# The first norm's scale ahead of its shift, the shift carried through the projection as a bias

**Profile.** One profiled execution on the slowest core, in us unless ns is written; L12 is line 12 of the kernel. 1 busy time (PEld: TensorE's weight loads), 2 busy tenths in 40 slices (PEclk: granted clock), 3 DMA queues, 4 the chain that ended last, 5 costly groups with the idle time before them and its releaser, 6 DMA issues.

```text
span 1071.0 us, 16359 instructions; the slowest of 8 cores (1062.6 to 1071.0 us)
## 1 busy us (share of the span) xinstructions
PE 991.4 (93%) x6333; PEld 668.4 (62%) x6333; DVE 816.3 (76%) x1383; ACT 589.8 (55%) x843; POOL 150.2 (14%) x254
## 2 busy tenths in 40 slices
PE   0578989999999999999997999999999999999988
PEld 0235668888888885867885654455555555555543
DVE  7284486779998787787652578798888888888877
ACT  1141247777786756222223554477777777777762
POOL 3242322122222200012324200000000000000000
PEclk9985999999999999999997898799999999999998
DMA  8999999897898876855758999999999999999991
GB/s 270 333 331 325 297 340 300 273 326 272 290 297 304 274 278 224 248 190 159 231 206 264 307 336 329 343 314 339 331 331 339 323 342 329 329 340 325 341 332 72
DMA packets 88076, 314.17 MB, mean 293 GB/s; under 512 B 12008, under 2 KB 12472, under 8 KB 87152
## 3 DMA queue, kind: packets, MB, share of 16 engines
q1 hardware_dynamic: 54112, 191.61, 53.9%
q0 software_dynamic: 33568, 121.27, 34.4%
q10 hardware_dynamic: 320, 0.26, 0.1%
HBM read 311.72 MB, written 1.38 MB: 292 GB/s over the span
## 4 chain that ended last, share of the span: by engine, by line
PE 69%; DMA 15%; DVE 10%; ACT 3%; issue 2%; POOL 0%; ACTq 0%; DVEq 0%; POOLq 0%
PE psb L724 12%; PE psb L725 11%; PE psb L1369 9%; PE psb L1371 9%; PE psb L1370 9%; DMA adr<-ada 7%; PE psb L439 7%; DVE wlo L411 5%; DMA rawr<-wst 4%; ACT whi L405 2%; DMA rawx<-wst 2%; PE psb L939 2%; PE psb L1435 1%; PE psb L1041 1%; PE psb L1342 1%
## 5 line engine op out<-in xcount | busy, mean ns | idle before, releaser
L411 DVE TENSOR_TENSOR wlo<-raw,whi 128x1024 fp32r<-128x1024 f32 x95 | 115.3, 1221 | 58.7 <-ACT whi L405 56.2
L439 PE MATMUL psb<-adr,scT 128*32 128x512 f32 x768 | 107.8, 664 | 52.3 <-DMA adr<-ada 47.1
L424 POOL DMA_DIRECT2D adr<-ada x192 | 102.1, 538 | 368.9 <-PE psb L439 332.1
L405 ACT ACTIVATE whi<-raw 128x1024 fp32r<-128x1024 f32 x95 | 100.1, 1058 | 63.5 <-DMA raw<-wst 31.0
L411 DVE TENSOR_TENSOR wlo<-rawx,whi 128x1024 fp32r<-128x1024 f32 x100 | 117.9, 1221 | 10.2 <-ACT whi L405 10.0
L724 PE MATMUL psb<-xhi,whi 128*128 128x256 f32 x400 | 122.1, 305 | 0.0
L725 PE MATMUL psb<-xlo,whi 128*128 128x264 f32 x400 | 114.2, 286 | 0.0
L725 PE MATMUL psb<-xhi,whi 128*128 128x264 f32 x400 | 113.8, 285 | 0.0
L725 PE MATMUL psb<-xhi,wlo 128*128 128x264 f32 x400 | 113.8, 284 | 0.0
L724 PE MATMUL psb<-xhi,wlo 128*128 128x256 f32 x400 | 112.8, 282 | 0.0
L724 PE MATMUL psb<-xlo,whi 128*128 128x256 f32 x400 | 112.6, 282 | 0.0
(11 more groups left out here) (322 smaller groups left out, 1953.8 us busy)
## 6 DMA issues: line engine op xcount, KB each, us to landing
adr<-ada POOLq DMA_DIRECT2D x192, 512.0 KB, 10.0
rawx<-wst SPq DMA_DIRECT2D x100, 512.0 KB, 18.7
raw<-wst SPq DMA_DIRECT2D x95, 512.0 KB, 8.4
rawr<-wst SPq DMA_DIRECT2D x68, 512.0 KB, 18.2
rawp<-wst SPq DMA_DIRECT2D x36, 512.0 KB, 18.4
rawn<-wst SPq DMA_DIRECT2D x24, 512.0 KB, 18.3
rawm<-wst SPq DMA_DIRECT2D x24, 512.0 KB, 18.3
xrow<-x SPq DMA_DIRECT2D x4, 1024.0 KB, 18.6
```

What stands on the lines that cost most here:

```text
L405: nc.scalar.activation(whi[W_SLOT[g]][:, :], raw[RAW_SLOT[g]][:, :], ACT.Copy).then_inc(S("w_hi"), 1)
L411: nc.vector.tensor_tensor(wlo[W_SLOT[g]][:, :], raw[RAW_SLOT[g]][:, :], whi[W_SLOT[g]][:, :].bitcast(F32), ALU.subtract).then_inc(S("w_lo" ...
L424: e.dma_start(adr[ADA_SLOT[n]][:, :, :].rearrange("p k n -> p (k n)"), a["ada"][n]).then_inc(S(f"adr{ADA_SLOT[n]}"), 16)
L439: mm = nc.tensor.matmul(ps[4][32 * j:32 * j + 32, :], scT[:, k, c0:c0 + 32], adr[ADA_SLOT[n + j // 2]][:, j % 2, :], start=k < 4 and m <= ...
```

**Timings so far.**

| what | before |
|---|---|
| time, median of 3 | 1076.28 us (1075.78 to 1078.35) |
| span of the profiled execution | 1071.0 us |
| TensorE busy | 991.4 us (93%) |
| VectorE busy | 816.3 us (76%) |
| ScalarE busy | 589.8 us (55%) |
| HBM moved | 314.17 MB, mean 293 GB/s |
| TensorE waits for `adr` blocks, 0 to 200 us | 47.1 us in 15 waits |

**Task.**

```python
mod = (jax.nn.silu(c) @ w_ada + b_ada).reshape(bsz, N_MOD, 1, D_MODEL)     # w_ada is 2048 x 12288
shift1, scale1, gate1, shift2, scale2, gate2 = (mod[:, i] for i in range(N_MOD))
h = _layer_norm(x) * (1 + scale1) + shift1          # 512 prompt rows and 8 sample rows per core
proj = h @ w_in                                     # q, k, v, forget logits, u
q, k, v, f_logit, u = jnp.split(proj, cuts, axis=-1)
att = attend(q, k, v, log_sigmoid(f_logit + b_f))
ssm, h_re, h_im = _s5(u, h0, ...)                   # a linear recurrence over the rows
mix = jnp.concatenate([att, ssm], axis=-1) @ w_o
x = _layer_norm(ALPHA * x + (1 + gate1) * mix, ln1_g, ln1_b)
h2 = _layer_norm(x) * (1 + scale2) + shift2
m = jnp.square(jax.nn.relu(h2 @ w_up)) @ w_down
x = _layer_norm(ALPHA * x + (1 + gate2) * m, ln2_g, ln2_b)
```

**Modification.** The first norm's four scale groups are loaded first, then the four shift groups, then eight more blocks that hold the k half of `w_in` for heads 4 to 7. The normalised x is only scaled; shift1 enters as two more moving columns (prompt, sample) of each projection from tile 4 on, whose product is a bias added when PSUM is read. The first four tiles are now key heads, computed without the shift; their bias comes from the eight more blocks multiplied by the shift (`bK`) and is added later (`k_shift`). Eight pairs stand ahead of the first slot, 28 lie in slots 0 to 11, and the other 56, with all 32 state-space pairs, lie in slots 12 to 33. The split u is written straight from PSUM and has two buffers.

```diff
-KINDS = "uuukkufukukukukkk"
+KINDS = "kkkkuuufuukuukukk"
+KHEAD = [4, 5, 6, 7, 0, 1, 2, 3]
-ADA_ORDER = [0, 4, 1, 5, 2, 6, 3, 7] + list(range(8, 24))
+ADA_ORDER = [4, 5, 6, 7, 0, 1, 2, 3, 24] + list(range(8, 24))
-ADA1 = 8
+ADA1 = 9
+KB = 8
-EARLY_AT = [40, 46, 52]
+BEFORE = 8
+ADA_EARLY = [(0, 2), (0, 5), (0, 7), (1, 2), (1, 5), (1, 7), (2, 2), (2, 5)]
+ADA_EARLY += [(g, k8) for g in range(3, 8) for k8 in (3, 7)] + [(8, 1), (8, 3), (8, 6), (9, 0), (9, 2), (9, 4)]
+ADA_EARLY += [(10, 1), (10, 4), (10, 7), (11, 2)]
-    for slots, n, per in ((range(EARLY, Q0 - 1), 56, 2), (range(Q1 + 1, Q1 + 9), 8, 1)):
+    for slots, n, per in ((range(12, Q0 - 1), 56, 2), (range(Q1 + 1, Q1 + 9), 8, 1)):
-for _g in list(range(2 * EARLY, Q0)) + [9, 17, 22, 28]:
+PAIR0 = 12
+for _n in range(GP):
+    _g = PAIR0 + _n * (Q0 - PAIR0) // GP
...
+                if m == KB:
+                    mm = nc.tensor.matmul(ps[4][32 * j:32 * j + 2, :], modT[:, k, :],
+                                          adr[ADA_SLOT[n + j // 2]][:, j % 2, :], start=k < 4, stop=k >= KC - 4)
+                    continue
...
         def modulate_high(e, j):
             for k in range(4 * j, 4 * j + 4):
-                nc.scalar.activation(xhi[:, k, :], xv[:, k, :], ACT.Copy).then_inc(S("m_hi"), 1)
+                nc.scalar.activation(xhi[:, k, 0:SEQ], xv[:, k, 0:SEQ], ACT.Copy,
+                                     scale=modT[:, KC + k, 0:1]).then_inc(S("m_hi"), 1)
...
+        def shift_high(e, i):
+            e.wait_ge(S("ada_m"), 6 + 2 * i)
+            ks = slice(8 * i, 8 * i + 8)
+            nc.scalar.activation(xhi[:, ks, NR_:], modT[:, ks, :], ACT.Copy).then_inc(S("sh_hi"), 1)
...
         def proj_mm(e, c, s, between):
+            if c == FIRST_U:
+                e.wait_ge(S("sh_lo"), s + 1)
+            width = HALF[1] + 2 if c >= FIRST_U else HALF[1]
-                    mm = nc.tensor.matmul(ps[b + 1][:, 0:HALF[1]], w, x[:, k, HALF[0]:], start=st, stop=en)
+                    mm = nc.tensor.matmul(ps[b + 1][:, 0:width], w, x[:, k, HALF[0]:HALF[0] + width], start=st,
+                                          stop=en)
...
+        def u_low(e, k):
+            for i, s in enumerate((s0, s1, s2)):
+                cs = slice(256 * i, min(256 * i + 256, NR_))
+                ins = V.scalar_tensor_tensor(ulo[k % 2][:, cs], s, b[:, i // 2:i // 2 + 1],
+                                             uhi[k % 2][:, cs].bitcast(F32), ALU.add, ALU.subtract)
...
+        def k_shift(e, i):
+            nc.scalar.activation(kT[:, h, 0:SEQ], kT[:, h, 0:SEQ], ACT.Identity, bias=bK[:, i, 0:1])
+            nc.scalar.activation(kT[:, h, SEQ:], kT[:, h, SEQ:], ACT.Identity, bias=bK[:, i, 1:2])
...
+        def q_sums(e):
+            V.tensor_scalar(qsum[:, 0:NO], ident[0:QR, 0:NO], ident[0:QR, OWN:OWN + 1], None, ALU.add)
...
+                if s == 7:
+                    own(V.tensor_tensor(v, v, vm8[:, 0:7].unsqueeze(1).unsqueeze(3).to_broadcast([P, 2 * GP, 7, 4]),
+                                        ALU.mult))
```

More of the change, by code:

```diff
@@ L33 @@
 O0 = SEQ - NO
+NX = NR_ + 2
+QR = NX - O0
 HALF = (256, NR_ - 256)
@@ L66 @@
 EARLY = 3
-TILES = [(c, s) for s in range(2) for c in range(EARLY)] + [(c, s) for c in range(EARLY, 17) for s in range(2)]
+FIRST_U = 4
+TILES = [(c, s) for s in range(2) for c in range(EARLY)] + [(3, 0), (3, 1), (4, 0), (5, 0), (4, 1), (5, 1)]
+TILES += [(c, s) for c in range(6, 17) for s in range(2)]
 def tile_slot(c, s):
@@ L434, in ada_mm @@
             c0 = CPAD - 2 * max(0, m - ADA1)
+            if q == 0 and m == KB:
+                e.wait_ge(S("ada_m"), KB)
             for x in (n, n + 1):
@@ L458, in ada_sum @@
                 e.wait_ge(S("ada_m"), m)
+            if m == 3:
+                e.wait_ge(S("D_pre"), 1)
             if m < ADA1:
@@ L534, in keep_rows, with modulate_high @@
                                      ps[q].rearrange("p (k n) -> p k n", n=P), ACT.Copy).then_inc(S("x_val"), 1)
-        def modulate(e, j):
+        def modulate_high(e, j):
             e.wait_ge(S("x_val"), 17)
-            e.wait_ge(S("ada_m"), 2 * j + 2)
+            e.wait_ge(S("ada_m"), j + 1)
             for k in range(4 * j, 4 * j + 4):
[L541 to L544, removed]
+                nc.scalar.activation(xhi[:, k, 0:SEQ], xv[:, k, 0:SEQ], ACT.Copy,
+                                     scale=modT[:, KC + k, 0:1]).then_inc(S("m_hi"), 1)
@@ L621, in ssm_gain, with page_offs @@
             ins.then_inc(S("gain"), 1)
+        def page_offs(e):
+            e.wait_ge(S("totl"), 1)
+            e.wait_ge(S("ada_m"), 3)
+            nc.tensor.matmul(ps[5][0:PAGES, 64:64 + H], later, totl[:, :], start=True, stop=True).then_inc(S("offs"), 1)
         def gain_spread(e):
+            tile_out(e, 2)
             e.wait_ge(S("gain"), 1)
@@ L652, in ssm_in_matrix, with ssm_powers @@
                 S("Bb"), 1)
[L654 to L659, removed]
+        def ssm_powers(e, own, xs):
+            if xs[0] == 1:
+                V.tensor_copy(LP[:, 0, 0, :], COS)
+                V.tensor_scalar(LP[:, 0, 1, :], SIN, -1.0, None, ALU.mult)
+                own(V.tensor_copy(LP[:, 0, 2, :], SIN))
+            for x in xs:
                 p = EXPS[x - 1]
@@ L731, in proj_src, with proj_bias, bias_keep @@
             b = proj_bank(c)
-            return psb[:, b, 0:HALF[0]], psb[:, b + 1, 0:HALF[1]]
+            return psb[:, b, 0:HALF[0]], psb[:, b + 1, 0:HALF[0]], psb[:, b + 1, HALF[0]:HALF[1]]
+        def proj_bias(c):
+            b = proj_bank(c)
+            return psb[:, b + 1, HALF[1]:HALF[1] + 2]
+        def bias_keep(e, c):
+            n = sum(x >= FIRST_U and x != FT_[0] for x in range(c + 1))
+            nc.scalar.activation(bcol[:, :], proj_bias(c), ACT.Copy).then_inc(S("b_col"), 1)
+            e.wait_ge(S("b_col"), n)
@@ L734, in proj_done, with u_high @@
         def proj_done(e, c):
             e.wait_ge(S("w_used"), tile_slot(c, 1) + 1)
-        def u_out(e, c):
+        def u_high(e, k):
+            c = UT[k]
             proj_done(e, c)
[L740 to L747, removed]
+            if k == 0:
+                e.wait_ge(S("ada_used"), 8 * KB + 4)
+            elif k == 1:
+                e.wait_ge(S("ada_t"), ADA1)
+            else:
+                e.wait_ge(S("u_row"), 4 * k - 4)
+            bias_keep(e, c)
+            for i, s in enumerate(proj_src(c)):
+                ins = nc.scalar.activation(uhi[k % 2][:, 256 * i:min(256 * i + 256, NR_)], s, ACT.Identity,
+                                           bias=bcol[:, i // 2:i // 2 + 1])
+            ins.then_inc(S("u_hi"), 1)
@@ new lines, in u_low @@
+        def u_low(e, k):
+            c = UT[k]
+            e.wait_ge(S("u_hi"), k + 1)
+            b = proj_bias(c)
+            s0, s1, s2 = proj_src(c)
+            for i, s in enumerate((s0, s1, s2)):
+                cs = slice(256 * i, min(256 * i + 256, NR_))
+                ins = V.scalar_tensor_tensor(ulo[k % 2][:, cs], s, b[:, i // 2:i // 2 + 1],
+                                             uhi[k % 2][:, cs].bitcast(F32), ALU.add, ALU.subtract)
+            ins.then_inc(S("u_sp"), 1)
+            V.tensor_scalar(uown[:, 7 - k, 0:NO], s1[:, O0 - 256:], b[:, 0:1], None, ALU.add)
+            V.tensor_scalar(uown[:, 7 - k, NO:], s2, b[:, 1:2], None, ALU.add).then_inc(S("uf_ev"), 1)
@@ L753, in f_take @@
             e.wait_ge(S("small_in"), 80)
-            s0, s1 = proj_src(c)
-            V.tensor_scalar(lg[:, 0:HALF[0]], s0[0:H, :], bfc[:, 0:1], None, ALU.add)
-            V.tensor_scalar(lg[:, HALF[0]:], s1[0:H, :], bfc[:, 0:1], None, ALU.add).then_inc(S("uf_ev"), 1)
+            e.wait_ge(S("dk_st"), 16)
+            b = proj_bias(c)
+            for i, s in enumerate(proj_src(c)):
+                ins = V.tensor_scalar(lg[:, 256 * i:min(256 * i + 256, NR_)], s[0:H, :], bfc[:, 0:1],
+                                      b[0:H, i // 2:i // 2 + 1], ALU.add, ALU.add)
+            ins.then_inc(S("uf_ev"), 1)
         def f_plus(e, own):
@@ L797, in copy_out @@
             proj_done(e, c)
-            s0, s1 = proj_src(c)
-            nc.scalar.activation(dst[:, 0:HALF[0]], s0, ACT.Copy)
-            nc.scalar.activation(dst[:, HALF[0]:], s1, ACT.Copy).then_inc(S("kv_ev"), 1)
+            src = proj_src(c)
+            if c >= FIRST_U:
+                bias_keep(e, c)
+            for i, s in enumerate(src):
+                cs = slice(256 * i, min(256 * i + 256, NR_))
+                if c >= FIRST_U:
+                    ins = nc.scalar.activation(dst[:, cs], s, ACT.Identity, bias=bcol[:, i // 2:i // 2 + 1])
+                else:
+                    ins = nc.scalar.activation(dst[:, cs], s, ACT.Copy)
+            ins.then_inc(S("kv_ev"), 1)
         def k_out(e, c):
@@ L875, in q_turn @@
             for b in range(4):
-                mm = nc.tensor.transpose(ps[7][:, b * OWN:b * OWN + OWN], qrow[:, b * P:b * P + P], ident[0:OWN, 0:OWN])
```

(140 more changed lines are left out.)

141 lines of the change are left out of this document (69 added, 72 removed).

**Forecast.** Conditioning-matrix transfers bind until the first state-space pair near 160 us, then VectorE for 228 us, so the last pair ends near 390 us instead of 400, about 10 us earlier: 1066 us, 8 in 10 between 1054 and 1076.

**Effect.** Slower: a run takes 1.8% more time than it did.

The changed kernel took 1096.45 us, the kernel before 1075.83 us in the same series of runs: ratio 1.0183, 95% interval 1.0163 to 1.0204, slower by some 20 us. The eight cores now spread over 15 us (1079.6 to 1094.6 us in the profiled execution), against 8 us before (1062.6 to 1071.0 us).

What follows compares the result with a forecast made beforehand.

Steps and rivals of the forecast that it cites:

- The first projection near 54 us: Start of the kernel: with eight pairs and the normalised rows ahead, the first projection matmul moves from 102.37 to near 54 us.
- The first state-space pair near 160 us, by counting bytes at full rate: Up to slot 12: some 49 MB at 325 to 340 GB/s, about 150 us, with startup about 160; before, 169.3 us.
- the last pair was to end near 390 us: End of the state-space pairs: the last one ends near 390 us instead of 400, about 10 us earlier.
- VectorE binds from there, 228 us at 93% busy: From the first state-space pair, 32 pairs in 22 slots: VectorE has 212 us of work, 228 us at 93%.
- The 93%: State-space stretch: the busy share VectorE was said to have reached before, used to turn 212 us of work into 228.
- TensorE's own work was priced at 200 us for 22 slots: The 22 slots with the state-space pairs: TensorE would need about 200 us, less than VectorE's 228 us.
- The transfers had been put at 208 us: The 22 slots with the state-space pairs: transfers would need about 208 us, less than VectorE's 228 us.
- The added blocks' transfer, 12 us, and their matmuls, 4 us off the limit: Eight further blocks: 4.2 MB, 12 us of transfer already counted in the 160 us; matmuls add 4 us off the limit.
- The way to the other side, 1081 us: Slots 0 to 33: TensorE waits in order on interleaved blocks, pairs start no earlier, end later; 1081 us, slower 0.08.
- Later stages just shift: Stages after the state-space pairs: they only move in time with what lies ahead; no change of their own.

**Why the prediction was wrong.**

It forecast 1066 us, between 1054 and 1076, with 0.80 on faster; the kernel took 1096.45 us against 1075.83 us before, ratio 1.0183 (1.0163 to 1.0204).

**The main cause.** The change starts the projections 45.6 us earlier, but most of that was TensorE's own work, moved behind the start, and the idle time that was saved comes back: the change puts 56 pairs of conditioning blocks and 31 state-space pairs into slots 12 to 32 (before: 38 and 24), where TensorE waits in turn for blocks and for ScalarE. The table has the mean of the eight cores in us. "Lower clock" is busy time multiplied by what was missing from the full granted clock, an estimate from the trace; "work" is the rest. "Waits off" is the changed kernel with the blocks of slots 12 to 33 transferred by half, u's tiles 2 to 6 read one slot later and the shift's columns made earlier.

```
                       before    after   waits off
ahead of slot 0         101.3     55.7      55.6
   idle                  45.5     31.1      31.2
   lower clock           12.2      3.1       2.9
   work                  43.7     21.5      21.4
slot 0 to slot 33       289.8    353.1     333.4
   idle                   3.5     25.0      11.8
   lower clock            2.5     12.4       7.8
   work                 283.8    315.8     313.8
start of slot 33        391.1    408.9     389.0
```

Ahead of slot 0 the change gains 14 us of idle time and 9 us of lower clock. Behind it, it pays 21 us of idle time, 10 us of lower clock and 10 us of work that is new and not only moved: 18 us lost at the start of slot 33, and nearly nothing behind that. Two waits make the idle time of slots 12 to 32, on the profiled core 16.7 us where there had been none: for late blocks (8.8 us in 9 waits) and for ScalarE's copy of a pair out of PSUM (7.8 us in 4), which stands in its queue behind the reading of a u tile that TensorE has not finished. With u's tiles read one slot later alone the ratio stayed at 1.0173; with half-sized blocks in those slots alone it was 1.0125; with both, and the shift's columns made earlier (alone worth nothing, 1.0186), it was 1.0048, and slot 33 began at 389.0 us, 2 us ahead of the kernel before. So the waits are up to 14 us of the 20 us lost (0.0135 of 1076 us; by the intervals some 9 to 20 us). That is an upper bound, as half-sized blocks leave the transfers at a share of 0.63 to 0.68 there, more slack than better timing of whole blocks could make.

**The first projection near 54 us: right.** It ran at 57.1 us on the profiled core and at 54.4 to 56.6 us on the others. But TensorE's idle time ahead of it only fell from 47.0 to 33.0 us on the profiled cores: of the 21 pairs of blocks that stood there 13 went behind it, and their matmuls with them. The gain to be had there was 14 us of idle time and some 9 us of lower clock, not 45 (the prediction says 40; its own two starts, 102.4 and 54 us, are 48 apart). The prediction never made this sum, and it would have asked for slots 0 to 33 without a new wait.

**The first state-space pair near 160 us, by counting bytes at full rate: the step that failed.** It came at 197.6 us on the profiled core, and at 188.4 to 197.4 us on the others. In the prediction's own sum this term is the whole miss: the last pair was to end near 390 us, 10 us earlier than before, and its last matmul started at 419.1 us, 22 us later than before. Of the 37.6 us, about 3 lie ahead of slot 0, 28 in slots 0 to 11, and 6 in slot 12, where the pairs start. Slots 0 to 11 took 134 us, from 57.1 to 191.2 us, where the prediction had 106 us of transfers and no price for TensorE. But TensorE was busy for 121.7 us of them: 113 us of work at the full clock, more than the 106 us, and some 9 us for a granted clock of 0.83 in slots 0 to 2 and 0.86 in slots 10 and 11. Idle time is the other 12.4 us, 6.7 of it ahead of slot 10, for the low part of the shift's columns, which VectorE made behind other work of its queue. The transfers did not run at full rate either: their share was 0.82, because the added blocks hold the ring until slot 10 can use them; the queue stood still for 22.6 us, and from 175 to 180 us 3 GB/s moved. That gap was no cause on its own: with the later blocks laid into the ring's buffers in another order the queue's longest stop was 13.7 us, and the ratio was 1.0171.

**VectorE binds from there, 228 us at 93% busy: wrong in its mechanism, right in its number by luck.** The pairs did take 221.5 us (197.6 to 419.1 us), but with three quarters of the trees' levels left out the changed kernel stayed at 1.0178, and the kernel before at 0.9999, and with every tree in place and the waits off slots 12 to 32 shrank from 224.7 to 205.3 us. High busy time of an engine that runs ahead is no bound. The 93% is not in the trace either: the busy times of VectorE's groups of instructions, which overlap, add up to some 188 us from 200 to 400 us, but the engine was busy for 173.0 us, 86%:

```profile
200.00:400.00 200.00, 200.00 (x1599) 164.52 (x1598) 172.98 (x396) 143.22 (x275) 41.38 (x79) 1.00 0.85 286
```

TensorE's own work was priced at 200 us for 22 slots, 9.1 us a slot; with the waits taken away it measured (205.3 - 2.8) / 21, 9.6 us a slot. The transfers had been put at 208 us, 9.5 us a slot. The prediction then took the largest of the loads for the time. With loads this equal both waits appeared, and each filled the time when the other was taken away. That the rings (two weight blocks, seven conditioning blocks) are too short to lend time from slot to slot is an argument; longer rings were not tried.

**The added blocks' transfer, 12 us, and their matmuls, 4 us off the limit: one harmless, one not.** With these transfers cut to a sixteenth the kernel was no faster (1.0210). Their 32 matmuls took 5.0 us (1.89 + 3 x 1.04 us), some 3.8 us of it at the full clock, as priced; but they are on the limit, as TensorE is full in those slots. They are part of the 10 us of new work. The larger part was not priced at all: the same 1584 projection matmuls up to slot 33, counted from each start to the next, took 204.7 us at the full clock after and 197.8 us before. What makes that was not tried; the changed kernel goes from one kind of matmul to another 189 times up to slot 33, the kernel before 143 times. None of this new work was taken away alone. With the waits off it is still there, slot 33 begins 2 us early all the same, and the spans averaged over the eight cores and the runs are 1069.6 us against 1068.8 us before; so the 5 us that 1.0048 leaves on the slowest core can't be put down to it, and stay open.

**The way to the other side, 1081 us: the right mechanism, too cheap.** It named in-order waits on interleaved blocks while transfers, VectorE and TensorE are near full, with 0.08 on slower. It had the pairs begin as late as before; they began 28 us later, and the time came out at 1096 us. It did not name the second wait, for ScalarE's copy.

**Later stages just shift: right.** From slot 33 to the end 677.1 us before, 678.7 us after.

The Trainium skill, DMA: Bandwidth & Descriptors, Specifications, gives about 358 GB/s as the HBM limit of one core. The 20 us windows of this kernel from 200 to 320 us showed 319 to 354 GB/s at a share of 0.95 to 1.01, so the transfers were at their bound there, just under the page's figure:

```profile
200.00:220.00 20.00, 17.22 (x135) 12.57 (x134) 13.55 (x35) 12.97 (x28) 4.41 (x9) 1.00 1.01 338
300.00:320.00 20.00, 16.72 (x119) 12.76 (x119) 16.50 (x39) 12.29 (x27) 4.18 (x8) 0.91 1.00 354
```

**What to carry to other kernels.**

Before moving a start forward, add up what the limiting engine really loses ahead of it, idle time and lower clock, and subtract what is lost there after the move: here 14 us of idle time and 9 us of clock, not 45. Price every stretch for each engine, also one that seems to be bound by transfers: in slots 0 to 11 the bytes made 106 us, and TensorE's own work was 113 us. Then look at the stretch that takes the work in: if two resources come out within a tenth of each other (here 9.6 and 9.5 us a slot) and work passes between them in program order through a few buffers, expect more than the larger of the two. When several waits share such a stretch, take them away together as well as singly; alone each showed at most 0.6%, together 1.35%.

**What was not expected of the hardware.**

A short stall costs more than itself. After TensorE's 6.7 us gap ahead of slot 10 its granted clock was 0.50 in the next 5 us window and 0.87 in the one after, that is half of 2.4 GHz and the way back; over 4.25 and 5.00 us of busy time that makes some 3 us more. The kernel before read 1.00 over 102.4 to 397 us, but 0.53 from 80 to 102.4 us, between its own waits for blocks, and the change won that back. The Trainium skill, TensorE: Matmul & The Clock Gate, Part 1: The HAM clock gate, has an idle array at 1.2 GHz and a busy one at 2.4 GHz; the windows at 0.50 and at 1.00 agree.

The cores also drifted apart. Before, the start of slot 33 lay between 388.4 and 393.9 us on the eight cores; after, between 403.1 and 415.9 us; with the waits taken away, between 385.0 and 391.1 us, though the spans of that kernel's cores still ended up 15 us apart, so part of the spread arises later. Which core was last changed from run to run (core 5, 4, 0 and others), so it is no property of one core; the time, that of the slowest, pays for the spread. What sets it off was not tried.
